# Expert stage of a decoder step: one wait for all rows and modulation vectors ahead of the first residual

## What was changed

Before, the prompt's modulation vectors are loaded first, each row tile has a semaphore of its own, and the samples' vectors (eight loads) are counted on a further one that only the fifth tile waits for. After, the rows are loaded first, then all the modulation vectors, with one semaphore for the rows and one for the vectors; VectorE waits for both in full ahead of the first tile's residual. The loads themselves are the same.

```diff
--- before.py
+++ after.py
@@ -2123,8 +2123,7 @@
 
     PS = m.PS
     XR = 3
-    x_in = [sem(f"r_x_in{i}") for i in range(TILES)]
-    mod_in, mods_in, rw_in, rw_ok, split_ok, h_out = sem("r_mod_in"), sem("r_mods_in"), sem("r_rw_in"), sem("r_rw_ok"), sem("r_split_ok"), sem("r_h_out")
+    x_in, mod_in, rw_in, rw_ok, split_ok, h_out = sem("r_x_in"), sem("r_mod_in"), sem("r_rw_in"), sem("r_rw_ok"), sem("r_split_ok"), sem("r_h_out")
     y_ps, x2_ok, sq_ok, rt_ok, h_ok, hT_ps, hT_ok, lg_ps = [sem("r_" + x) for x in ("y_ps", "x2_ok", "sq_ok", "rt_ok", "h_ok", "hT_ps", "hT_ok", "lg_ps")]
     chain, pch, exp_in, exp_ok, cnt_ok, cnt_ps, rank_ps = [sem("r_" + x) for x in ("chain", "pch", "exp_in", "exp_ok", "cnt_ok", "cnt_ps", "rank_ps")]
     lg_ok, ovf_ok, base_ps, put_ok, ids_ps, ids_ok, te_ok, choice_ok = [sem("r_" + x) for x in ("lg_ok", "ovf_ok", "base_ps", "put_ok", "ids_ps", "ids_ok", "te_ok", "choice_ok")]
@@ -2201,13 +2200,10 @@
                 sp.dma_start(wu, t["expert_w_up"][0, e].rearrange("(p k) n -> p k n", k=KD)).then_inc(done, 16)
                 sp.dma_start(wd, t["expert_w_down"][0, e].rearrange("(p c) n -> p c n", c=DC)).then_inc(done, 16)
 
-            sp.dma_start(mod[:, 0].rearrange("p a d -> p (a d)"), m.mod_dram.ap()[0, 2 * D:5 * D].partition_broadcast(P)).then_inc(mod_in, 16)
             for i in range(PT):
-                sp.dma_start(m.x2[:, i, :], t["x_prompt"][0, i * P:(i + 1) * P, :]).then_inc(x_in[i], 16)
-            sp.dma_start(m.x2[0:NB * TS, PT, :], t["x_sample"].rearrange("b j d -> (b j) d")).then_inc(x_in[PT], 16)
-            for b in range(NB):
-                sp.dma_start(mod[b * TS:(b + 1) * TS, 1].rearrange("p a d -> p (a d)"),
-                             m.mod_dram.ap()[1 + b, 2 * D:5 * D].partition_broadcast(TS)).then_inc(mods_in, 16)
+                sp.dma_start(m.x2[:, i, :], t["x_prompt"][0, i * P:(i + 1) * P, :]).then_inc(x_in, 16)
+            sp.dma_start(m.x2[0:NB * TS, PT, :], t["x_sample"].rearrange("b j d -> (b j) d")).then_inc(x_in, 16)
+            spread_rows(sp, m, mod, 2, 3, mod_in)
             for n in range(3):
                 load_base(n)
             sp.wait_ge(y_ps, TILES)
@@ -2546,11 +2542,9 @@
             V.tensor_scalar(tri[:, 1, :], emp[:, :], 0.0, 1.0, ALU.is_ge, ALU.mult)
             V.tensor_scalar(cst[:, :], own[:, :], -1.0, float(T * (NE - 1)), ALU.mult, ALU.add)
             link(V.memset(lg[:, :, :], 0.0))
-            dve.wait_ge(mod_in, 16)
+            dve.wait_ge(x_in, 16 * TILES)
+            dve.wait_ge(mod_in, 16 * SPREAD_DMAS)
             for i in range(TILES):
-                dve.wait_ge(x_in[i], 16)
-                if i == PT:
-                    dve.wait_ge(mods_in, 16 * NB)
                 residual(i)
                 if i:
                     turned(i - 1)
```

## The program it belongs to

```python
def finish_layer(x, o_nsa, o_dn, g1, sh2, sc2, g2, lp):
    x = x + g1 * (jnp.concatenate([o_nsa, o_dn], axis=-1) @ lp['w_out'])
    return x + g2 * hier_moe(modulate(x, lp['norm_ffn_g'], sh2, sc2), lp)

def modulate(x, g, shift, scale):
    return rmsnorm(x, g) * (1 + scale) + shift

# hier_moe: each token goes to the two best experts of its best group
    for e in range(N_EXPERTS):
        he = jax.nn.silu(x @ lp['w_gate'][e]) * (x @ lp['w_up'][e])
        y = y + gates[:, e:e + 1] * (he @ lp['w_down'][e])
```

## Where the time went without the edit

| | |
|---|---|
| time, median of 3 runs | 1115.66 us (1112.26 to 1115.69) |
| profiled execution, its own time | 1115.69 us |
| its span, first to last instruction | 1113.9 us |
| mean granted TensorE clock | 0.922 of full |
| TensorE matmul busy | 977.1 us (88%) |
| VectorE busy | 442.0 us (40%) |
| ScalarE busy | 311.9 us (28%) |
| DMA, main hardware queue | 188.93 MB, 48.4% of 16 engines' span |

### Profiler output for the unedited kernel

The page is one execution under the profiler, slowest core; times in us unless marked ns, Lnnn a source line. Parts: engine busy times, 40 slices in busy tenths (PEclk is TensorE's granted clock), DMA queues, the critical chain, the costliest instruction groups (busy, mean ns, idle before and its releaser), DMA issues. The chain is left out here.

```text
span 1113.9 us, 20428 instructions
## 1 busy us (share of the span) xinstructions
PE 977.1 (88%) x7999; PEld 637.9 (57%) x7999; DVE 442.0 (40%) x899; ACT 311.9 (28%) x706; POOL 269.1 (24%) x396
## 2 busy tenths in 40 slices
PE   3899999999899989998899998994799888778866
PEld 0556777776656858887455664454455444444432
DVE  2200000023655257776568761456222222223216
ACT  5100000003564122233367641111133222222222
POOL 6000000231002147800246532000223333323310
PEclk9999999998998989899899999995799888988888
DMA  9996326134800030000644245908399999999944
GB/s 338 360 352 222 137 107 151 31 103 118 278 1 7 1 46 4 3 3 8 181 115 125 74 154 163 336 21 345 141 391 387 395 375 370 368 392 381 375 155 169
DMA packets 86870, 214.00 MB, mean 192 GB/s; under 512 B 31478, under 2 KB 54702, under 8 KB 71087
## 3 DMA queue, kind: packets, MB, share of 16 engines
q1 hardware_dynamic: 73874, 188.93, 48.4%
q0 software_dynamic: 10144, 20.47, 5.9%
q10 hardware_dynamic: 2756, 3.27, 0.8%
HBM read 254.83 MB, written 29.75 MB: 255 GB/s over the span
## 5 line engine op out<-in xcount | busy, mean ns | idle before, releaser
L2286 POOL DMA_INDIRECT ys_dram<-late,ids x49 | 45.3, 924 | 179.5 <-ACT late L2484 172.1
L514 PE MATMUL PS<-hT,wring 128*128 128x288 f32 x256 | 83.5, 408 | 0.0
L515 PE MATMUL PS<-hT,wring 128*128 128x288 f32 x256 | 83.0, 406 | 0.0
L2658 DVE COPY mixT<-PS 128x128 f32<-128x128 f32 x49 | 14.3, 291 | 172.2 <-PE PS L2395 127.0
L2376 PE MATMUL PS<-ring,mixT 128*64 128x256 f32 x304 | 73.7, 398 | 3.9 <-DVE mixT L2644 3.7
L2377 PE MATMUL PS<-ring,mixT 128*64 128x256 f32 x304 | 73.8, 398 | 0.0
L2280 POOL DMA_INDIRECT mixT<-h_dram,ids x49 | 46.5, 950 | 112.0 <-DVE ids L2625 89.7
L2376 PEld LDWEIGHTS PS<-ring,mixT 128*64 128x64 f32 x304 | 43.5, 146 | 35.7 <-issue 14.7
L2310 PE MATMUL PS<-late,mixT 128*128 128x512 f32 x128 | 57.2, 607 | 1.7 <-PEq L2706 1.7
L565 POOL DMA_DIRECT2D late<-in_cache_cmp_k_dram x32 | 17.2, 537 | 171.3 <-issue 171.3
L514 PEld LDWEIGHTS PS<-hT,wring 128*128 128x128 f32 x256 | 48.2, 190 | 16.7 <-issue 2.1
(11 more groups left out here) (539 smaller groups left out, 2185.6 us busy)
## 6 DMA issues: line engine op xcount, KB each, us to landing
ring<-in_expert_w_gate_dram SPq DMA_DIRECT2D x25, 1024.0 KB
ring<-in_expert_w_up_dram SPq DMA_DIRECT2D x25, 1024.0 KB
ring<-in_expert_w_down_dram SPq DMA_DIRECT2D x25, 1024.0 KB
late<-in_w_ada_dram SPq DMA_DIRECT2D x8, 2048.0 KB
late<-in_expert_w_gate_dram SPq DMA_DIRECT2D x8, 1024.0 KB
late<-in_expert_w_up_dram SPq DMA_DIRECT2D x8, 1024.0 KB
late<-in_expert_w_down_dram SPq DMA_DIRECT2D x8, 1024.0 KB
mod_r<-in_expert_w_gate_dram SPq DMA_DIRECT2D x8, 1024.0 KB
```

The costliest lines, as they stand in the source:

```text
L514: MM(PS[:, b, 0:HALF], lhs, hT[:, k, 0:HALF], **s)
L515: last = MM(PS[:, b + 1, 0:HALF], lhs, hT[:, k, HALF:NTOK], **s)
L2286: pool.indirect_dma_start(m.ys_dram.ap(), bass.IndirectOffsetOnAxis(ap=ids[:, 1, j:j + 1], axis=0), yr[:, n % 2, :], None, bounds_check=LA ...
```

## Forecast, written ahead of the run

TensorE was taken to set the pace at the expert stage's start. A first residual 8.5 us later, less 4.7 us of slack, idles it 3.8 us: 1115.7 + 3.8 = 1119.5 us, range 1114.5 to 1122.5.

## Measured

The kernel now needs 0.57% more time.

| | before | after |
|---|---|---|
| time, median of 17 runs | 1113.63 us (1108.83 to 1117.73) | 1120.29 us (1115.73 to 1123.62) |
| ratio, 95% interval | | 1.0057 (1.0044 to 1.0070) |
| profiled execution, its own time | 1115.69 us | 1117.61 us |
| its span | 1113.9 us | 1116.0 us |

The kernel became slower by 0.57%, between 4.9 and 7.8 us of 1113.63. The two profiled executions differ by less, 1.9 us, mostly since in the one of before the expert stage began 3.4 us later than in the one of after; the diff touches nothing ahead of that stage. The rows count records, and one float32 matmul of the projection leaves two of them (experiment 3): the x64 of the first two tiles are 32 matmuls, the x32 of the third tile 16.

The account below looks back on a forecast made before the run.

Parts of the forecast that it names:

- the prediction's cause: Start of the expert stage: the first residual waits for eight sample modulation loads before wanted only by the fifth tile.
- The landing of the loads: Eight loads, read as the queue's low stretch from 694 to 704, land at 704 to 706, estimate 705.
- The rival reading: Eight loads land by 701, weight traffic slowing the queue to 704; slack takes all, 1115.7 us; "same" had 0.36.
- The slack and the gap: First residual starts 8.5 us later, less 4.7 slack: TensorE idles some 3.8 us before the first transposes.
- The sum: Whole kernel: 1115.7 us plus 3.8 us of TensorE idling gives 1119.5 us.
- a lower clock behind the gap: After TensorE's gap the granted clock may fall, as at the stage's start, adding up to about 2 us.
- That the loss stays: Rest of the projection, routing and gates of later weight loads move with the 3.8 us, so it stays.
- Why loads into eight partitions are slow: Queue at 694 to 704: fall from about 390 to 135-190 GB/s read as eight loads, each into only eight partitions.

Follow-up runs that it names:

- experiment 3: The changed kernel with eight extra projection matmuls, whose result nobody reads, ahead of the first transposes; 1119.92 us, ratio 1.0075 (1.0057 to 1.0092).

## Looking back

### Why the prediction's cause was right and its sum too small

**Main cause.** In the changed kernel VectorE waits ahead of the first row tile's residual for eight small modulation loads that only the fifth tile needs, and this wait makes the loss of 6.4 us (ratio 1.0057). With that one wait put back to the fifth tile, in the changed kernel, the time was 1112.36 us, 1.0005 (0.9996 to 1.0015) of the original; with that one wait moved ahead in the original kernel it was 1119.27 us, 1.0068 (1.0052 to 1.0084). The order of the loads and the merged row semaphore cost 2.0 us of slack and no time that the first interval shows.

**The landing of the loads: right.** The prediction read the stretch in which the queue fell from about 390 to 135-190 GB/s as the eight loads, and put their landing at 24.3 us after the stage's first matmul (705 in the trace of before). In the kernel after, the residual that they release starts at 25.7, as the low stretch ends. The rival reading, that weight traffic makes the low stretch, is right for a part: with the weights held back until the eight loads had landed, these alone ran at 80 to 117 GB/s, and the residual started at 23.1; where it did not wait for them it started at 17.8. So, by one trace of each kernel, 5.3 of the 7.9 us that these loads cost the residual are their own, and 2.6 are shared traffic.

**The slack and the gap: right, by two errors that cancel.** The prediction subtracted 4.7 us of slack from a residual 8.5 us later and expected TensorE to idle 3.8 us; the trace shows 3.83. The residual was in fact 9.9 us later. But the slack was larger too, some 6 us: the projection of the first two tiles took 30.66 us where the profile before had 29.40, with the clock low for longer at the stage's start. The first 8 us of the stage, before and then after (granted clock third from the end: 0.61 and 0.96, then 0.50 and 0.75):

```profile
680.66:684.66 4.00, 3.96 (x6) 1.84 (x7) 0.00 (x0) 0.00 (x0) 2.89 (x17) 0.61 0.75 250
684.66:688.66 4.00, 4.00 (x10) 1.69 (x9) 0.54 (x4) 0.00 (x0) 1.41 (x8) 0.96 0.91 333
```

```profile
677.29:681.29 4.00, 3.95 (x5) 1.85 (x6) 0.00 (x0) 0.00 (x0) 2.88 (x17) 0.50 0.70 239
681.29:685.29 4.00, 4.00 (x8) 1.62 (x7) 0.54 (x4) 0.00 (x0) 1.42 (x8) 0.75 0.76 258
```

Nothing points to the change as the cause of that start: with the wait put back the two tiles took 30.70 us, and in the original with only the wait moved 30.71. The seven other profiles had 30.6 to 30.7, so as far as these profiles tell, the 4.7 us hung on the start of that one execution, and that 3.8 came out is luck.

**The sum: too small, and the step is the clock.** The prediction gave a loss of 3.8 us, and left what a lower clock behind the gap might cost outside the sum, as up to about 2 us. Measured were 6.4 us (a ratio of 1.0057 to 1113.63). That the predicted time, 1119.5 us, nevertheless lies within 1 us of the measured 1120.29 is luck: it was added to a median of three runs, 1115.66, which was 2.0 us above the one of 17. Behind the gap the granted clock fell from 1.00 to 0.50, TensorE's lower level; the eight transposes took 1.97 us instead of 1.04 and the third tile's matmuls 15.81 instead of 13.90: 0.9 + 1.9 = 2.8 us. With the gap, 3.8 + 2.8 = 6.6, which accounts for the 6.7 that the projection lost: its last logits start 87.5 us after the stage's first matmul, and 80.8 with the wait put back. These are the rows of the last logits, in the changed kernel and then with the wait put back:

```profile
764.87 1.92 PE L2330 MATMUL PS<-rw,aux 128*64 128x36 f32 x16 [0.78 <-DVE aux L2526]
```

```profile
759.06 1.92 PE L2333 MATMUL PS<-rw,aux 128*64 128x36 f32 x16 [0.78 <-DVE aux L2529]
```

In the original with only the wait moved, where the gap was 2.9 us, the clock cost 1.6 us. When four matmuls without use filled the gap, with no change to any wait, the clock stayed up, the last logits came 2.9 us sooner than in the changed kernel run beside it, and the median fell by 1.9 us, to 1.0038 (1.0023 to 1.0053) from 1.0058 (1.0037 to 1.0078). The intervals overlap, so the size of the clock's share is shown by the trace and only supported by the time.

**That the loss stays: right.** Everything behind the projection is released by it, so the loss reaches the end. The last row of the chain that ended last, in the changed kernel and then in the one with the wait put back (start us, us, what):

```profile
1110.59 1.28 DVE x L2673
```

```profile
1104.54 1.28 DVE x L2678
```

From the first projection matmul to the end of these rows are 434.5 us (1110.59 + 1.28 - 677.34) and 427.6 us (1104.54 + 1.28 - 678.24): some 7 us apart at the end, 6.7 at the last logits. In this pair nothing is given back in the 49 expert tiles. One pair shows that to 2 or 3 us only: from the last logits to the end of that row, the eight profiles took 345.9 to 349.4 us. The one of the original took 349.3 and the one of the changed kernel 347.0, so these two are 7.9 us apart at the last logits and 5.6 at the end. That the loss stays rests on the medians, 6.4 us lost and none with the wait put back.

**Why loads into eight partitions are slow: only in part.** The Trainium skill, page "DMA: Bandwidth & Descriptors", section "Why a DMA increments its semaphore by 16 and not by 1", says that a transfer is spread over the largest number of DMA engines, at most 16, that divides the slowest dimension (other than 1) of both its sides, so one into eight partitions goes to eight engines. The trace agrees in what it can show: while only the eight loads ran, the 16 engines were busy 0.36 to 0.52 of the time. Half of the engines would explain half of the rate, an estimated 205 GB/s of the 410 that the weight loads reached; measured were 80 to 117, and no run here shows what takes the rest.

**Still open.** With the weights held back until these loads had landed, the gap in the profiled execution was 1.2 us and the clock behind it stayed up, yet the median was 1118.31 us, between 1114.59 (the profiled one) and 1123.85. The longer executions had the lower mean granted clock (0.920 at 1123.85, 0.929 at 1114.59); what lowered it, no trace shows.

### What to carry to other kernels

A wait put ahead of a loop for what only its last turn needs is priced by when the last of those loads lands, less the slack of the first turn's result at the engine that sets the pace: here 9.9 us of delay less some 6 of slack. Add what the clock loses behind the gap: here 2.8 us on top of 3.8, and 1.6 on top of 2.9 with the wait moved in the original, so a gap of a few microseconds on TensorE cost about one and a half times to nearly twice its length. Small loads into few partitions deserve a look of their own, since the 0.79 MB of these eight took some 7 us with the queue to themselves, where at the 410 GB/s of the weight loads it would be an estimated 1.9.

### What the hardware showed that was not expected

- Eight loads of 96 KB, each into eight partitions, ran at 80 to 117 GB/s when alone in the queue, where the weight loads into 128 partitions ran at 401 to 434; together with weights, in the changed kernel, the queue moved 139 to 197 GB/s in all, so the weights were slowed too.
- After gaps of 2.9, 3.8 and 4.5 us on TensorE the transposes took 1.97 us, at the lower clock; after gaps of 0.6 and 1.2 us they took 1.10 and 1.09 us, at the full one. The length of the last gap is not the whole story: at the stage's start a gap of 1.67 us, with 0.30 us of matmul and a gap of 1.38 us ahead of it, was followed by a clock of 0.50 in the changed kernel and of 0.61 in the original (mean of the first 4 us).
- A float32 matmul of 128x512 shows as two records of 0.43 us each; a filler sized by one of them was twice as long as meant.
